# The last doubling level of the S5 rotation tables, made one step later

## The edit

The doubling levels of the tables get a function of their own, `prep_levels`. After step 5, 9, 11 or 15 it makes the levels up to half of the table. The last level, six operations of 128x512 that end in `s_ptab`, comes one step later, between the two groups of residual sums.

```diff
             own.wait()
-            m = 1
-            while m < NB:
+            prep_levels(c, 1, NB // 2)
+
+        def prep_levels(c, m, end):
+
+            cos, sin = p_tab[:, 0], p_tab[:, 1]
+            while m < end:
                 if m < NB // 2:
...
                 resid(n % 5, 0, 4)
+                if chunk_at(l, n - 1, 1) is not None:
+                    prep_levels(chunk_at(l, n - 1, 1), NB // 2, NB)
                 if chunk_at(l, n, 1) is not None:
                     prep_within(chunk_at(l, n, 1))
```

## The program it belongs to

```python
for layer in range(DEPTH):
    h = rmsnorm(x, p['norm_mix'][layer])
    ...                                  # chunk_sgu, rglru_block or s5_block
    x = x + out
    x = x + sqrelu_ffn(rmsnorm(x, norm_ffn[layer]), w_ff1[layer], w_ff2[layer])

def sqrelu_ffn(h, w1, w2):
    return jnp.square(jax.nn.relu(h @ w1)) @ w2

def s5_block(...):
    dt = jnp.exp(log_dt)[:, None]
    mag = jnp.exp(lr * dt)
    ab_re, ab_im = mag * jnp.cos(li * dt), mag * jnp.sin(li * dt)
    ...                                  # linear recurrence with the complex factor ab
```

## The kernel as it stood

| | before |
|---|---|
| median of 3 runs | 2985.46 us |
| profiled execution | 2986.25 us |
| span of its slowest core | 2985.2 us |
| TensorE (PE) busy | 2827.1 us, 95% |
| VectorE (DVE) busy | 1476.6 us, 49% |
| ScalarE (ACT) busy | 1353.6 us, 45% |
| chain that ended last | PE 81%, DVE 8%, issue 4%, ACT 3%, DMA 2% |

### Profiler output for the unedited kernel

How to read it: one execution, slowest core, us unless ns; L and a number is a source line. 1 busy time by engine, 2 the same in 40 slices (tenths; PEclk the granted TensorE clock), 3 DMA queues, 4 the chain that set the end, 5 groups by cost and what they waited for, 6 DMA issues and landing times.

```text
span 2985.2 us, 48590 instructions; the slowest of 8 cores (2970.8 to 2985.2 us)
## 1 busy us (share of the span) xinstructions
PE 2827.1 (95%) x17779; PEld 1384.1 (46%) x17779; DVE 1476.6 (49%) x2743; ACT 1353.6 (45%) x2265; POOL 135.7 (5%) x209
## 2 busy tenths in 40 slices
PE   6899999999788899999999999999999999999997
PEld 3444444444233444444456544444444444444444
DVE  2564464744788735655579663212214663221225
ACT  3545343333899753343443225343345445334353
POOL 1000000000000000000003200000000000000000
PEclk8999999999889899999999999999999999999998
DMA  9115032242000333232035405113113014213003
GB/s 191 44 17 92 14 74 48 67 85 51 7 1 1 66 55 67 46 71 64 32 100 157 94 8 85 29 29 57 29 29 79 1 19 71 37 21 57 1 1 117
DMA packets 85485, 157.73 MB, mean 53 GB/s; under 512 B 20524, under 2 KB 29060, under 8 KB 83208
## 3 DMA queue, kind: packets, MB, share of 16 engines
q0 software_dynamic: 51680, 92.54, 19.0%
q1 hardware_dynamic: 33576, 62.09, 6.4%
HBM read 218.25 MB, written 28.88 MB: 83 GB/s over the span
## 4 chain that ended last, share of the span: by engine, by line
PE 81%; DVE 8%; issue 4%; ACT 3%; DMA 2%; DVEq 0%; POOL 0%; ACTq 0%; SPq 0%; POOLq 0%
PE ps L828 75%; PE ps L1196 2%; DMA W<-w_in_a 2%; DVE p_tab L1860 1%; PE ps L1239 1%; PE ps L1248 1%; PE ps L832 1%; DVE xc L2339 1%; DVE p_tt L1860 1%; DVE p_tab L1866 1%; DVE xn_l_t L1835 1%; PE ps L1210 1%; PE ps L986 0%; DVE p_tab L1863 0%; DVE xf L1835 0%
## 5 line engine op out<-in xcount | busy, mean ns | idle before, releaser
L828 PE MATMUL ps<-hb_l,W 128*128 128x512 bf16 (+1 forms) x5120 | 936.0, 343 | 22.5 <-DVE x L1847 18.4
L828 PE MATMUL ps<-xn_l_t,W 128*128 128x512 bf16 (+1 forms) x5120 | 939.5, 342 | 6.5 <-DVE xn_l_t L1835 3.8
L1847 DVE TENSOR_TENSOR x<-ps,x 128x512 f32<-128x512 f32 (+1 forms) x720 | 423.4, 597 | 1014.1 <-PE ps L828 1011.6
L1455 ACT ACTIVATE rl<-ps 128x512 f32<-128x512 f32 (+1 forms) x640 | 331.6, 518 | 936.8 <-PE ps L828 924.9
L828 PEld LDWEIGHTS ps<-hb_l,W 128*128 128x128 bf16 x5120 | 433.8, 98 | 511.3 <-issue 33.2
L828 PEld LDWEIGHTS ps<-xn_l_t,W 128*128 128x128 bf16 x5120 | 434.9, 98 | 493.4 <-issue 12.8
L1460 ACT ACTIVATE hb_l<-rl 128x512 bf16<-128x512 f32 (+1 forms) x640 | 355.5, 555 | 59.9 <-ACT rl L1455 1.5
L828 PE MATMUL ps<-xnT,W 128*128 128x512 bf16 (+1 forms) x1280 | 233.6, 343 | 8.6 <-ACT vg L1544 3.5
L1389 ACT ACTIVATE sq<-x 128x4096 bf16<-128x4096 f32 (+5 forms) x53 | 136.9, 2583 | 78.8 <-DVE x L1847 44.0
L828 PEld LDWEIGHTS ps<-xnT,W 128*128 128x128 bf16 x1280 | 108.5, 98 | 131.9 <-issue 13.0
L1835 DVE SCALAR_TENSOR_TENSOR xn_l_t<-x,gains,rs 128x512 bf16<-128x512 f32 (+1 forms) x152 | 87.5, 649 | 131.7 <-ACT rs L1403 131.7
(11 more groups left out here) (260 smaller groups left out, 2127.8 us busy)
## 6 DMA issues: line engine op xcount, KB each, us to landing
W<-w_ff POOLq DMA_DIRECT2D x64, 1024.0 KB, 13.7
xin<-xp SPq DMA_DIRECT2D x16, 512.0 KB, 7.4
W<-w_in_a POOLq DMA_DIRECT2D x8, 1024.0 KB, 14.2
t_scr<-p_tab SPq DMA_DIRECT2D x8, 1024.0 KB, 4.1
c_tab<-t_scr SPq DMA_DIRECT2D x8, 1024.0 KB, 5.6
y_p<-yo SPq DMA_DIRECT2D x16, 512.0 KB, 3.3
c_kc<-w_scr SPq DMA_DIRECT2D x8, 768.0 KB, 4.5
W<-w_out_a POOLq DMA_DIRECT2D x4, 1024.0 KB, 13.3
```

What stands on the lines that cost most here:

```text
L828: ins = pe.matmul(out, lhsT=l_, rhs=r_, start=(i == 0), stop=(i == n - 1))
L1455: act.activation(out=rl[:, :w], in_=ps[:, bk, :w], func=AF.Relu).then_inc(a_free, 1)
L1847: dve.tensor_tensor(x[:, oc, t0:t0 + w], ps[:, bk, :w], x[:, oc, t0:t0 + w], ALU.add).then_inc(d_free, 1)
```

## Forecast, written ahead of the run

TensorE was taken to set the pace, busy almost without a gap. From 2985.5 us, 13.9 us of residual waits go and 16.8 us of new load waits come: 2988.4 us, between 2982 and 2994.

## On the chip

Run time went up by 0.51%.

| | before | after |
|---|---|---|
| median of the runs | 2985.33 us | 3003.79 us |
| ratio to before, 95% interval | | 1.0051, 1.0034 to 1.0067 |
| profiled execution | 2986.25 us | 3004.73 us |
| span of core 5, the slowest before | 2985.2 us | 2995.6 us |
| span of core 3, the slowest after | 2981.4 us | 3003.7 us |

The change makes the kernel slower by 0.51%, which is 0.0051 * 2985.3 = 15 us. The medians stand 18 us apart because they also count disturbed executions; the ratio leaves those out. Every core became slower, by 10.4 to 23.0 us in the two traces. Which one ends last changes from one execution to the next.

The account below looks back on a forecast made before the run.

Parts of the forecast that it names:

- The gain: Feed-forward blocks, step after each table: first four sums start 4.2 us earlier, all eight TensorE residual-sum waits go, -13.9 us.
- The new wait: Steps 6 and 10, both layers: TensorE waits for the later p_cdup load, four times 4.1 to 4.3 us, +16.8 us.
- The clock: Slow side, behind each new wait: TensorE's clock drop could add 1.7 us a time, about 2995 us; not summed.

## Review

### Why the prediction was right in its direction and wrong in its size

The kernel was forecast to slow down by 2.9 us (2985.5 to 2988.4, range 2982 to 2994). It slowed down by 15 us: the ratio is 1.0051, the median 3003.79 us. The main cause: SyncE issues the next chunk's loads behind the write of a table that is now finished after the fourth residual sum, so the load of `p_cdup` reaches TensorE late four times, and TensorE's clock falls behind each of these waits. The waits cost 17.4 us on core 5 (the slowest in the trace of before) and 23.1 us on core 3 (the slowest in the trace after), the clock about 8 us more on either. With only the loads issued ahead of the table, and the late level kept, the kernel took 2967.96 us, 18.5 us less than before the change; with the same order of loads and the table where it was, 2985.11 us, no gain. Two steps of the forecast failed: the sum left out the slower matmuls behind the new waits, 7.8 us on the mean of the eight cores, and it took the new waits at 16.8 us, the size on one core, where the mean is 20.1 us.

**The gain: right.** The forecast was that VectorE comes to the first four sums 4.2 us earlier and all eight waits of TensorE for them vanish, 13.9 us. They vanished on every core: all of TensorE's waits for residual sums in the two blocks were 12.6 to 14.8 us before and are 0.6 us after. Made late only where no transposes follow in the same step, the level brought 8 us (2978.91 us, ratio 0.9973).

**The new wait: right in kind, place and number, too small in size.** It was put at 4.1 to 4.3 us, four times, 16.8 us, from core 5's trace. On core 5 it measured 17.4 us, the least of the eight cores. The others show 17.7 to 23.1 us, the mean is 20.1 us. The step that failed is taking one core's landing time for all. In the first of the four places (step 6 of layer 0) the two last loads landed in a median of 2.8 us on core 3, where they took 1.8 us before; on core 5 it was 1.9 us in both traces. In the third place (step 6 of layer 1) it was 2.8 to 3.2 us on cores 0 to 3, where it was 1.8 to 1.9 us before, and 1.9 to 2.2 us on cores 4 to 7. Why the load lands later on those four cores was not tried.

**The clock: the term that was left out, and the largest error.** The forecast named it as the slow side only, 1.7 us a time, and left it out of the sum. It rested on one row of core 5 before the change, 32 matmuls in 8.75 us where 7.07 us is usual, behind a wait of 2.66 us:

```profile
1311.23 8.75 PE L828 MATMUL ps<-hb_l,W 128*128 128x512 bf16 x32 [2.66 <-DVE x L1847]
```

After the change the slow stretch came all four times on all eight cores. On core 3 the 64 matmuls behind the transposes took 15.92, 16.24, 15.75 and 16.32 us in place of 13.98, together 8.3 us. That an idle TensorE causes it is shown by the run in which 20 matmuls without use were put into the wait: the load came as late, the clock stayed at 1.00 in the window behind it, the 64 matmuls took 13.98 us, and the kernel took 2988.03 us (ratio 1.0008). The row of before was a warning: if it happened once behind 2.66 us, it was to be priced in the sum behind 4.1 us. The same trace has four more such stretches, on cores 1, 3 and 6. Even with the forecast's 1.7 us a time, its slow side came to 2995 us, which its own range, up to 2994, left out. The Trainium skill, "TensorE: Matmul & The Clock Gate", section "What's actually happening", says that the clock is gated by how busy the engine has been lately; the trace agrees, with a granted clock of 0.67 over the 6 us behind the first wait on core 3, and 1.00 behind the filled wait on the slowest core of that run.

**A wait that the forecast didn't name: small.** ScalarE waits for the last table's write to memory before it squares the first tile late in layer 1's block (step 18). This write now starts later, and TensorE waited 0.6 to 1.2 us for ScalarE. The size goes with the landing of that write: in the changed kernel 0.6 us of wait at 5.0 us of landing and 1.2 us at 5.6 us; in the run with the loads ahead 1.0 to 1.1 us at 5.4 to 5.5 us, 0.4 us at 4.8 us and none at 4.0 to 4.2 us. In the run with the late level for two chunks, and in the one with the filled wait, it landed in 3.8 to 4.2 us and TensorE didn't wait. Why it takes longer in some runs is open.

The sum with measured terms, as means of the eight cores: 13.0 us of waits gone, 1.1 us of the clock drops of before gone, 20.1 + 7.8 + 0.9 us new, which makes +14.7 us; the mean span grew by 17.0 us. For core 5: -13.8 - 1.7 + 17.4 + 7.9 + 1.2 = +11.0 us; its span grew by 10.4 us. For core 3: -13.6 - 1.7 + 23.1 + 8.3 + 1.2 = +17.3 us; its span grew by 22.3 us. Of these, 17.7 us are there at the last transposes in layer 1 (1408.6 us before, 1426.3 us after); the last 4.6 us come behind them, where the change adds only the wait for ScalarE, and the cause of the rest is open.

### What to carry to other kernels

Before work is moved later on an engine that isn't the limit, follow what its end releases, and everything that stands behind that release in the same queue: here an unrelated load waited behind the table's write in program order, and putting it ahead turned a loss of 15 us into a gain of 18.5 us. The Trainium skill, "DMA: Bandwidth & Descriptors", section "Rules for kernel authors", says to issue a DMA early and wait on its semaphore late; the trace agrees, as the loads issued 19 us ahead of the transposes cost no wait. Price a new wait of TensorE with the slower matmuls behind it, not with the idle time alone, and on more than one core.

### What the runs showed of the hardware

- Behind idle times of 4.2 to 6.0 us the granted clock fell at all four places on all eight cores, and 64 matmuls took 15.1 to 16.6 us in place of 13.98. Idle times of 1.2 to 1.95 us always left the next 32 matmuls at 7.07 us. In between, the length alone doesn't tell: of 15 idle times of 2.03 to 2.66 us in the kernel before, the one with only the loads moved and the one with the late level for two chunks in each layer, nine were followed by 8.75 us (the shortest 2.05 us) and six by 7.07 us (the longest 2.57 us); the one longer of these waits, 3.68 us, was followed by 8.75 us.
- Useless matmuls can be cheaper than idleness: 20 of them in each of four waits, 4.48 us each time, went with a kernel 13 us faster.
- The same small load, issued at the same place of the program, took 1.8 to 2.4 us to land on the eight cores before the change (medians in step 6 of layer 0) and 1.9 to 2.9 us after it. The 1 MB write ahead of it went from 4.1 us to as much as 4.4 us. The cause is open.
